# Three edits to the order of weight preparation and of one projection in a two-layer decoder kernel on eight cores

## The chip, the cores and the metric

One Trainium2 chip, all eight cores. The kernel is written by hand: each engine has its own instruction stream, and the streams are tied only by semaphores. No data passes between cores; each core makes 128 of the 1024 tokens of the output and recomputes what it needs of the tokens before them. The metric is the device time of the slowest core, in microseconds (us).

## The reference, cut to what matters

```python
def reference(x, mem, positions, pre_norm_g, post_norm_g, mem_norm_g, w_mem_kv, a_w_in, ...):
    h = x                                            # (1, 1024, 1024) float32
    for layer in range(2):
        xn = rms_norm(h, pre_norm_g[layer])
        mem_n = rms_norm(mem, mem_norm_g[layer])     # 256 memory tokens
        if layer == 0:
            z = xn @ a_w_in[0]
            q_pre, f_pre, i_in, g_main, mq, g_mem = split_cols(z, A_IN_SPLITS)
            o_main = hgrn2_mixer(q_pre, f_pre, i_in, lb_all[0], a_out_norm_g[0]) * silu(g_main)
            o_mem = memory_attention(mq, mem_n, w_mem_kv[0]) * silu(g_mem)
            y = concat([o_main, o_mem]) @ a_w_out[0]
        else:
            kv = rms_norm(h, kv_norm_g) @ w_kv_shared         # the shared keys and values
            k_sh, v_sh = rope(kv[:, :256]), kv[:, 256:]
            z = xn @ b_w_in[0]
            q, g_main, mq, g_mem = split_cols(z, B_IN_SPLITS)
            o_main = sliding_window_sink_attention(rope(q), k_sh, v_sh, b_sinks[0]) * silu(g_main)
            o_mem = memory_attention(mq, mem_n, w_mem_kv[1]) * silu(g_mem)
            y = concat([o_main, o_mem]) @ b_w_out[0]
        h = h + rms_norm(y, post_norm_g[layer])
    return h
```

## The kernel before, in words

**Units.** Every weight matrix is cut into units of 256 rows by 512 columns (512 KB, in SBUF 128 partitions x 1024 floats). There are 108, numbered in the order of their use by `plan()`: 0 to 3 forget gates of the first four heads, 4 to 11 queries `q` (two chunks of four), 12 to 15 values, and so on; 48 to 59 the output projection of layer 0 (`out0`: 48 to 53 for the first 512 columns, 54 to 59 for the others), 60 to 63 `mk1` (memory keys of layer 1), 64 to 67 `bq0` (queries of layer 1, first chunk), 68 to 71 `kv` (shared keys and values), 72 to 75 `bq1`, 76 to 79 `bmq` (memory queries), 80 to 83 `mv1`, up to 107. Here unit 10 stands for the third unit of the second chunk of the queries.

**Three steps per unit.** SyncE loads a unit into a slot (`load`, L849), in order of number, as soon as TensorE has released the unit that held the slot. There are six slots, and eight from unit 54 on. ScalarE makes the upper part, `w_high(first, end)` (L911, `w_hi`, float32r), VectorE the rest, `w_low(first, end)` (L1398, `w_lo` = `w_raw` - `w_hi`). TensorE waits for `w_lo` of the unit (`split`, L329) and adds three products for each block of 128 rows: upper by upper, upper by rest, rest by upper. A product with 512 columns is one matmul.

**The order of the work** is written out by hand in each engine's stream. The calls of `w_high` stand in ScalarE's stream between the other work (norms, exponentials, copies out of PSUM), those of `w_low` in VectorE's, and each engine executes its stream strictly from top to bottom. A unit whose load has not landed holds up everything that stands behind its `w_high` on ScalarE.

**Banks.** Projections go through four banks of PSUM (`Z`); job j uses bank j % 4 and waits until job j - 4 has been read (`job_taken`). Small transposes and attention products go through four others (`S`, `begin`, `turn`, L425).

**Around the queries (units 4 to 11).** TensorE runs `q_job(0)` and `q_job(1)` (L554 to L556), each as two parts of eight blocks; both parts use the chunk's four units, so a unit's `w_lo` is awaited only in the first part. `q_job(1)` meets unit 10 at its block 4. After block 5 comes `kd_turn(1)`, six transposes of the decayed keys of head 1, which waits for VectorE's `decay_keys(1)` (L1503); then unit 11. VectorE's stream there is `w_low(8, 9)`, `f_sums(1)` (three scans), `w_low(9, 10)`, `f_keys(2)` (L1510 to L1513), `w_low(10, 11)`, `decay_keys(1)`, `w_low(11, 12)`. ScalarE's is `w_high(8, 9)`, `f_sigmoid(2)`, `w_high(9, 10)`, `f_decay(1)` (L995, waits for the scans), `w_high(10, 11)`, `kd_copy(0)`, `f_exp(3)`, `w_high(11, 12)`, `f_log(2)` (waits for `f_keys(2)`). After the queries come the values, two jobs at a time; the second pair needs the banks of the last two query jobs, of which VectorE's `q_scale(3)` (L1467, L1468) frees the last.

**Around `out0`.** TensorE makes the first 512 columns for both blocks of 128 tokens (`pair`), then the other 512 columns for block 1 and after it for block 0, both with units 54 to 59, which the second of them releases. In ScalarE's stream `w_high(54, 56)` stands ahead of, and `w_high(56, 62)` behind, the squares of the first two jobs (`y_square`, L1262); in VectorE's `w_low(54, 56)` ahead of, and `w_low(56, 62)` behind, `y_bias` and `y_gain` (L1786, L1795).

**Around the shared keys and values.** `h_turn(1, i)` and `h_turn(0, i)` transpose the new residual stream of block 1 and block 0; ScalarE and VectorE split them into `KHI` and `KLO` (L1285, L1819), those of block 0 just ahead of `w_high(68, 78)` and `w_low(68, 70)`. `pair("kv", ...)` (L805) then makes both blocks, unit by unit: job `kv` for block 0, job `kv` + 1 for block 1. ScalarE copies both results out of PSUM behind `w_high(68, 78)` (`copy_job`, L1166), VectorE rotates both (`k_rotate`, L1881 to L1893) behind `w_low(73, 78)`, and TensorE transposes the rotated keys, `k_turn` (L745, L425), after the last block of `bq1`. ScalarE copies the result to `KTS` behind `w_high(79, 81)`. The first scores (`scores(0, 0)`, L761) stand after block 2 of `bmq` and need `KTS`.

Of the kernel before, what the change touches and what calls it, by code (L numbers as in the profile page):

```python
# [90 lines left out]
JOB, UNIT, UNITS = plan()  # L91
# [21 lines left out]
def build(nc, t):  # L113
    ctx = ExitStack()
    with ctx:
# [216 lines left out]
        def out0_job(w, ch):  # L332

            return JOB["out0"] + (w if ch == 0 else 3 - w)

        def slot_free(eng, u):

# [60 lines left out]
        def side_taken(eng, *names):  # L398

            for name in names:  # L400
                eng.wait_ge(s_side_read[side_use[name] % BANKS], side_use[name] // BANKS + 1)
# [6 lines left out]
        def _(pe):  # L408
# [303 lines left out]
            def pair(name, lhs_hi, lhs_lo, between, ready=None, ch=0, units=4, order=range(KB)):  # L712

                jobs([(JOB[name] + 2 * ch + w, win(lhs_hi, w), win(lhs_lo, w)) for w in range(2)], UNIT[name] + units * ch,
                     between=between, ready=ready, order=order)
# [86 lines left out]

            s_, p_ = scores, p_turn
            single("bq0", 0, {1: [h_turn(0, 0)], 2: [h_turn(0, 1)]}, ready=lambda k: pe.wait_ge(s_blo, k + 1))
            pair("kv", KHI, KLO, {}, ready=lambda k: side_taken(pe, ("h", 1, k // 4), ("h", 0, k // 4)))  # L805
            single("bq1", 0, {1: [bq_turn(0)], 3: [km_turn(1, 0)], 4: [km_turn(1, 1)], 7: [k_turn]})
            single("bmq", 0, {2: [s_(0, 0)], 5: [s_(0, 1)], 7: [bq_turn(1)]})
            pair("mv1", MHI, MLO, {0: [mqb_turn], 1: [s_(1, 0)], 3: [s_(1, 1)], 5: [p_(0, 0)], 6: [p_(0, 1)], 7: [mem_scores(2, 0)]})
# [93 lines left out]
        def _(act):  # L902
# [3 lines left out]
            def w_high(first, end):  # L906

                for u in range(first, end):
                    slot_free(act, u)
                    act.wait_ge(s_w_in[slot(u)], landed(u))  # L910
                    A(w_hi[slot(u)][:, :, :], w_raw[slot(u)][:, :, :], ACT.Copy).then_inc(s_w_hi, 1)  # L911
# [135 lines left out]
            for b in range(2):  # L1047
                if b:
                    turned_copy(0)
                    act.wait_ge(s_q, 4)  # L1050
                    o_copy(0, 0)
                    o_copy(0, 1)
                f_exp(4 * b)
                if b == 0:
                    act.wait_ge(s_lb_diff, 1)
                    A(lbt[:, :, :], lb2[:, :, :], ACT.Exp).then_inc(s_lb_exp, 1)
                f_sigmoid(4 * b)
                if b == 0:
                    f_exp(1)
                    f_log(0)  # L1060
                    f_sigmoid(1)
                    w_high(6, 7)
                    f_decay(0)
                    w_high(7, 8)
                    f_exp(2)
                    f_log(1)
                    w_high(8, 9)
                    f_sigmoid(2)
                    w_high(9, 10)
                    f_decay(1)  # L1070
                    w_high(10, 11)
                    kd_copy(0)
                    f_exp(3)
                    w_high(11, 12)
                    f_log(2)
                    f_sigmoid(3)
                    f_decay(2)
                    kd_copy(1)
                    w_high(12, 13)
                    q_exp(0)  # L1080
                    w_high(13, 14)
                    q_exp(1)
                    f_log(3)
                    w_high(14, 15)
                    q_sigmoid(0)
                    q_sigmoid(1)
                    w_high(15, 16)
                    f_decay(3)
                    kd_copy(2)
                else:  # L1090
                    for h in range(4, HEADS):
                        f_log(h)
                        f_decay(h)
                        if h == 6:
                            w_high(22, 24)
                        if h < 7:
                            f_exp(h + 1)
                            f_sigmoid(h + 1)
                        if h > 4:
                            kd_copy(h - 1)  # L1100
                level(b, 0)
                level(b, 1)
                if b:
                    kd_copy(7)
                    v_copy(1, 0)
                    v_copy(1, 1)
                    level(1, 2)
                    w_high(24, 26)
                    level(1, 3)
                else:  # L1110
                    level(0, 2)
                    w_high(16, 18)
                    v_copy(0, 0)
                    v_copy(0, 1)
                    kd_copy(3)
                    level(0, 3)
                    q_exp(2)
                    q_exp(3)
                level(b, 4)
                if b == 0:  # L1120
                    q_sigmoid(2)
                    q_sigmoid(3)
                v_copy(b, 2)
                v_copy(b, 3)
                for l in range(5, LEVELS):
                    level(b, l)
                v_copy(b, 4)
                v_copy(b, 5)
                q_decay(b)
                w_high(18 + 8 * b, 20 + 8 * b)  # L1130
                v_copy(b, 6)
                v_copy(b, 7)
                w_high(20 + 8 * b, 22 + 8 * b)
                if b == 0:
                    rope_sines()
# [28 lines left out]
            def copy_job(dst, j):  # L1164
                job_full(act, j)
                job_read(A(dst, bank(j), ACT.Copy), j)  # L1166
# [81 lines left out]
            w_high(51, 54)  # L1248
            o_high(2)
            o_high(3)  # L1250
            w_high(54, 56)


            def y_square(w, ch, j):
# [31 lines left out]

            for w in range(2):
                y_square(w, 0, out0_job(w, 0))
            w_high(56, 62)
            y_square(1, 1, out0_job(1, 1))  # L1290
            y_scale(1)
            h_scale(1)
# [44 lines left out]
                side_full(act, ("obT", 2))  # L1337
                A(OBHI[:, 8:OB, :], side(("obT", 2)), ACT.Copy).then_inc(s_ohi, 1)

            copy_job(KV[:, 0, :], JOB["kv"])  # L1340
            copy_job(KV[:, 1, :], JOB["kv"] + 1)
            w_high(78, 79)
            copy_side(QT[:, 0], ("bq", 0))
            for i in range(2):
# [42 lines left out]
        def _(dve):  # L1387
# [234 lines left out]
            for b in range(2):  # L1622
# [5 lines left out]
                if b == 0:  # L1628
# [20 lines left out]
                    w_low(8, 9)  # L1649
                    f_sums(1)  # L1650
                    w_low(9, 10)
                    f_keys(2)
                    w_low(10, 11)
                    decay_keys(1)
                    w_low(11, 12)
                    clamp(FE[1][:, :], s_fe, 4, s_fclamp)
# [194 lines left out]
            w_low(51, 54)  # L1851
            o_low(4, 2)
            o_low(5, 3)
            w_low(54, 56)
            y_bias(0)
            y_gain(0, 0)
            y_bias(1)
            y_gain(1, 0)
            w_low(56, 62)
            y_gain(1, 1)  # L1860
            add_branch(1)
            h_norm(1)
# [20 lines left out]
                return ins, *(a.rearrange("p (n f i) -> p n f i", f=2, i=DH // 2) for a in tmp)  # L1883

            def k_rotate(w):
                job_taken(dve, JOB["kv"] + w)
                if w:
                    dve.wait_ge(s_kr, 1)
                ins, c, s = rotary(KV[:, w, 0:2 * P], (RK[:, 0, :], RK[:, 1, :]), w)
                steps.then(ins)  # L1890
                o = KR[:, w, :].rearrange("p (n f i) -> p n f i", f=2, i=DH // 2)
                TT(o[:, :, 0, :], c[:, :, 0, :], s[:, :, 1, :], ALU.subtract)
                TT(o[:, :, 1, :], c[:, :, 1, :], s[:, :, 0, :], ALU.add).then_inc(s_kr, 1)  # L1893
# [57 lines left out]
            w_low(70, 73)  # L1951
            q_rotate(0)
            w_low(73, 78)
            k_rotate(0)
            k_rotate(1)
            w_low(78, 80)
            q_rotate(1)
            mask(0, 0, 0)
# [166 lines left out]
```

## Time and profile before

| | us |
|---|---|
| median of the runs shown (2: 480.64 to 480.82) | 480.73 |
| the profiled execution, its own time | 479.17 |
| span of its slowest core, core 2 | 477.4 |
| spans of the eight cores | 474.6 to 477.4 |
| TensorE busy on core 2 | 467.7 (98%) |
| VectorE busy | 342.1 (72%) |
| ScalarE busy | 301.2 (63%) |
| mean granted TensorE clock, all cores | 0.997 to 0.999 |

How to read the rows below: PE is TensorE, DVE VectorE, ACT ScalarE, SP SyncE; L1398 is line 1398 of the kernel; times are from the start of the span of the core in question. A row of the timeline has start, duration, engine, line, operation, output <- inputs with shapes and how often, and in square brackets the idle time of the engine just before it and what ended it. Matmuls are pipelined: one of 512 columns follows another every 0.227 us though its row is longer.

### The profile page before, as it was taken

What the parts mean: (1) busy time and instruction counts of PE and PEld (TensorE: products, weight loads), DVE (VectorE), ACT (ScalarE), POOL (GpSimd) and SP (SyncE); (2) the same over time, 40 slices, a digit from 0 to 9 for tenths busy, and PEclk for the clock granted to TensorE, in tenths of its full rate; (3) what the DMA queues carried; (4) which work ended last, traced back from release to release, by engine and by line L of the source; (5) the groups of instructions that cost most, each with busy time, mean ns of one, the idle gap of its engine ahead of it and who ended that gap; (6) DMA issues with size and microseconds to landing.
All of it is one profiled execution on the core that took longest, in us unless ns stands there. A gap on an engine that the chain in (4) does not pass through costs nothing.

```text
span 477.4 us, 7328 instructions; the slowest of 8 cores (474.6 to 477.4 us)
## 1 busy us (share of the span) xinstructions
PE 467.7 (98%) x2820; PEld 386.5 (81%) x2820; DVE 342.1 (72%) x529; ACT 301.2 (63%) x471; POOL 60.9 (13%) x39
## 2 busy tenths in 40 slices
PE   9999999999999999999999999999999999999995
PEld 8887899777888888877888888888868877787673
DVE  1697899989653555689444464768675997887885
ACT  3793878647433445473536595875467876679873
POOL 0000000186800000087900000000000000000000
PEclk9999999999999999999999999999999999999998
DMA  7950554100310004000346665646558777847991
GB/s 178 308 188 1 176 166 135 55 1 1 117 62 0 1 0 142 36 1 1 99 154 225 186 181 173 220 133 183 175 172 253 230 239 244 267 144 209 221 246 64
DMA packets 22517, 66.69 MB, mean 140 GB/s; under 512 B 4179, under 2 KB 4563, under 8 KB 22099
## 3 DMA queue, kind: packets, MB, share of 16 engines
q1 hardware_dynamic: 22483, 66.23, 45.3%
q8 instruction: 23, 0.38, 0.4%
q14 instruction: 11, 0.09, 0.1%
HBM read 65.69 MB, written 0.52 MB: 139 GB/s over the span
## 4 chain that ended last, share of the span: by engine, by line
PE 88%; DVE 7%; ACT 2%; issue 1%; DMA 1%; DVEq 0%; ACTq 0%
PE Z L447 18%; PE Z L449 17%; PE Z L448 17%; PE S L425 4%; PE Z L468 3%; PE Z L470 3%; PE Z L469 3%; PE S L614 2%; DVE w_lo L1398 2%; PE S L578 2%; PE Z L504 2%; PE Z L530 1%; PE Z L527 1%; DMA w_raw<-in_a_out 1%; PE Z L535 1%
## 5 line engine op out<-in xcount | busy, mean ns | idle before, releaser
L1398 DVE TENSOR_TENSOR w_lo<-w_raw,w_hi 128x1024 fp32r<-128x1024 f32 x107 | 130.4, 1251 | 33.4 <-ACT w_hi L911 33.1
L911 ACT ACTIVATE w_hi<-w_raw 128x1024 fp32r<-128x1024 f32 x107 | 109.5, 1054 | 27.6 <-DMA w_raw<-in_a_in 11.7
L447 PE MATMUL Z<-w_hi,XS 128*128 128x512 f32 x192 | 78.8, 410 | 0.5 <-issue 0.5
L449 PE MATMUL Z<-w_hi,XS 128*128 128x512 f32 x192 | 75.1, 391 | 0.0
L448 PE MATMUL Z<-w_lo,XS 128*128 128x512 f32 x192 | 74.9, 390 | 0.0
L2048 POOL TENSOR_TENSOR E<-E,T 128x512 f32<-128x512 f32 x14 | 25.9, 1851 | 174.3 <-ACT E L1024 173.8
L447 PEld LDWEIGHTS Z<-w_hi,XS 128*128 128x128 f32 x192 | 36.1, 188 | 8.0 <-issue 1.1
L449 PEld LDWEIGHTS Z<-w_hi,XS 128*128 128x128 f32 x192 | 36.0, 188 | 7.8
L448 PEld LDWEIGHTS Z<-w_lo,XS 128*128 128x128 f32 x192 | 36.2, 188 | 6.6 <-issue 0.2
L468 PE MATMUL Z<-XS,w_hi 128*128 128x512 f32 x80 | 32.2, 402 | 0.0
L470 PE MATMUL Z<-XS,w_lo 128*128 128x512 f32 x80 | 31.2, 390 | 0.0
L469 PE MATMUL Z<-XS,w_hi 128*128 128x512 f32 x80 | 31.2, 390 | 0.0
L1544 DVE TENSOR_TENSOR E<-CW 128x512 f32<-128x512 f32 x28 | 26.5, 986 | 0.0
L447 PE MATMUL Z<-w_hi,MHI 128*128 128x512 f32 x64 | 26.2, 409 | 0.0
L449 PE MATMUL Z<-w_hi,MLO 128*128 128x512 f32 x64 | 25.0, 391 | 0.0
L448 PE MATMUL Z<-w_lo,MHI 128*128 128x512 f32 x64 | 24.9, 390 | 0.0
L2049 POOL TENSOR_TENSOR E<-E,T 128x512 f32<-128x512 f32 x14 | 24.8, 1773 | 0.0
L1023 ACT ACTIVATE E<-E 128x512 f32<-128x512 f32 x14 | 9.1, 649 | 24.3 <-DVE E L1544 24.3
L447 PE MATMUL Z<-w_hi,BHI 128*128 128x512 f32 x48 | 21.1, 439 | 0.0
L447 PE MATMUL Z<-w_hi,OHI 128*128 128x512 f32 x48 | 19.3, 403 | 1.4 <-DVE w_lo L1398 1.2
L554 PE MATMUL Z<-XS,w_hi 128*128 128x256 f32 x64 | 18.4, 288 | 0.6 <-DVE w_lo L1398 0.6
L449 PE MATMUL Z<-w_hi,BLO 128*128 128x512 f32 x48 | 18.9, 393 | 0.0
(309 smaller groups left out, 1002.2 us busy)
## 6 DMA issues: line engine op xcount, KB each, us to landing
w_raw<-in_a_in SPq DMA_DIRECT2D x39, 512.0 KB, 4.0
w_raw<-in_b_in SPq DMA_DIRECT2D x24, 512.0 KB, 4.4
w_raw<-in_mem_kv SPq DMA_DIRECT2D x16, 512.0 KB, 4.7
w_raw<-in_a_out SPq DMA_DIRECT2D x12, 512.0 KB, 3.8
w_raw<-in_b_out SPq DMA_DIRECT2D x16, 256.0 KB, 6.0
x_raw<-in_x SPq DMA_DIRECT2D x7, 512.0 KB, 12.4
w_raw<-in_kv SPq DMA_DIRECT2D x4, 512.0 KB, 4.5
w_raw<-in_b_out SPq DMA_DIRECT2D x4, 512.0 KB, 7.6
```

What stands on the lines that cost most here:

```text
L425: ins = nc.tensor.transpose(out[:, i * P:(i + 1) * P], b, ident[:, :])
L447: mm(bank(j), hi(k), wh, start=(n == 0), stop=False)
L448: mm(bank(j), hi(k), wl, start=False, stop=False)
L449: ins = mm(bank(j), lo(k), wh, start=False, stop=end)
L468: mm(bank(j + half), wh, xhi[half][:, k, :], start=(k == 0), stop=False)
L469: mm(bank(j + half), wh, xlo[half][:, k, :], start=False, stop=False)
L470: ins = mm(bank(j + half), wl, xhi[half][:, k, :], start=False, stop=(k == KB - 1))
L911: A(w_hi[slot(u)][:, :, :], w_raw[slot(u)][:, :, :], ACT.Copy).then_inc(s_w_hi, 1)
L1398: TT(w_lo[slot(u)][:, :, :], w_raw[slot(u)][:, :, :], w_hi[slot(u)][:, :, :].bitcast(F32), ALU.subtract)\
L1544: ins = TT(e, c[:, :, :, f, :], c[:, :, :, 1, 0:1].to_broadcast([P, 2, n, half]), ALU.subtract)
L2048: GT(e[:, :, 0, :], e[:, :, 0, :], first[:, :, 0, :], ALU.mult)
L2049: GT(e[:, :, 1, :], e[:, :, 1, :], second[:, :, 1, :], ALU.mult).then_inc(s_hat, 1)
```

## The change

The new helper `kv_job(w)` gives job `kv` to block 1 and job `kv` + 1 to block 0. Instead of one pair, the shared keys and values are projected as two jobs, block 1 with all four units, then block 0 with the same four, which this second job releases; each waits only for its own block's `h` transposes. Copies and rotations follow that order. On ScalarE, `w_high` of unit 10 moves ahead of `f_decay(1)`, and `w_high` of units 56 and 57 ahead of the squares. On VectorE, `w_low` of unit 10 moves ahead of `f_keys(2)`, and `w_low` of unit 56 ahead of `y_bias` and `y_gain`.

```diff
+        def kv_job(w):
+
+            return JOB["kv"] + 1 - w
+
...
-            pair("kv", KHI, KLO, {}, ready=lambda k: side_taken(pe, ("h", 1, k // 4), ("h", 0, k // 4)))
+            for w in (1, 0):
+                jobs([(kv_job(w), win(KHI, w), win(KLO, w))], UNIT["kv"], last=(w == 0),
+                     ready=lambda k: side_taken(pe, ("h", w, k // 4)))
...
                     f_sigmoid(2)
-                    w_high(9, 10)
+                    w_high(9, 11)
                     f_decay(1)
-                    w_high(10, 11)
                     kd_copy(0)
...
-            w_high(54, 56)
+            w_high(54, 58)
...
                 y_square(w, 0, out0_job(w, 0))
-            w_high(56, 62)
+            w_high(58, 62)
...
-            copy_job(KV[:, 0, :], JOB["kv"])
-            copy_job(KV[:, 1, :], JOB["kv"] + 1)
+            copy_job(KV[:, 1, :], kv_job(1))
+            copy_job(KV[:, 0, :], kv_job(0))
...
                     w_low(9, 10)
+                    w_low(10, 11)
                     f_keys(2)
-                    w_low(10, 11)
                     decay_keys(1)
...
-            w_low(54, 56)
+            w_low(54, 57)
             y_bias(0)
...
-            w_low(56, 62)
+            w_low(57, 62)
...
             def k_rotate(w):
-                job_taken(dve, JOB["kv"] + w)
-                if w:
+                job_taken(dve, kv_job(w))
+                if w == 0:
                     dve.wait_ge(s_kr, 1)
...
             w_low(73, 78)
+            k_rotate(1)
             k_rotate(0)
-            k_rotate(1)
             w_low(78, 80)
```

## Rows read from the trace of the kernel before

**Rows 1.** The page, core 2: busy time of each engine, share of the span.
```profile
PE 467.7 (98%) x2820; PEld 386.5 (81%) x2820; DVE 342.1 (72%) x529; ACT 301.2 (63%) x471; POOL 60.9 (13%) x39
```
**Rows 2.** Spans and granted clocks by core, core 0.
```profile
core 0: 477.3 us, clock 0.998
```
**Rows 3.** Timeline of core 2, TensorE: around units 10, 11, the values, 56, 59.
```profile
70.43 0.28 PE L556 MATMUL Z<-XS,w_lo 128*128 128x256 f32 x1
71.30 0.39 PE L554 MATMUL Z<-XS,w_hi 128*128 128x256 f32 x1 [0.59 <-DVE w_lo L1398]
...
73.41 0.36 PE L554 MATMUL Z<-XS,w_hi 128*128 128x256 f32 x1
...
92.89 0.47 PE L447 MATMUL Z<-w_hi,XS 128*128 128x512 f32 x1 [0.49 <-issue]
...
350.01 0.50 PE L447 MATMUL Z<-w_hi,OHI 128*128 128x512 f32 x1 [0.27 <-DVE w_lo L1398]
...
355.30 0.50 PE L447 MATMUL Z<-w_hi,OHI 128*128 128x512 f32 x1 [0.91 <-DVE w_lo L1398]
```
**Rows 4.** Timeline of core 2, VectorE: units 9, 10 and 11, and `q_scale(3)`.
```profile
67.46 1.20 DVE L1398 TENSOR_TENSOR w_lo<-w_raw,w_hi 128x1024 fp32r<-128x1024 f32 x1
...
70.03 1.22 DVE L1398 TENSOR_TENSOR w_lo<-w_raw,w_hi 128x1024 fp32r<-128x1024 f32 x1
71.17 0.95 DVE L1503 TENSOR_TENSOR KP<-KP,CP 128x768 f32<-128x768 f32 x1
72.05 1.23 DVE L1398 TENSOR_TENSOR w_lo<-w_raw,w_hi 128x1024 fp32r<-128x1024 f32 x1
...
92.37 0.42 DVE L1468 TENSOR_TENSOR T<-Z,R 128x256 f32<-128x256 f32 x1
```
**Rows 5.** Load of unit 10 on core 2: its issue, and its time to landing.
```profile
L849 SPq DMA_DIRECT2D w_raw<-in_a_in x1: 328/328/328, 62.9 to 62.9; - x1
...
DMA to landing us min/median/max: 5.2/5.2/5.2
```
**Rows 6.** Timeline of core 0: ScalarE, upper part of unit 10.
```profile
70.05 1.06 ACT L911 ACTIVATE w_hi<-w_raw 128x1024 fp32r<-128x1024 f32 x1 [0.25 <-DMA w_raw<-in_a_in]
```
**Rows 7.** Timeline of core 0, VectorE: units 9, 11 and 59.
```profile
68.84 1.20 DVE L1398 TENSOR_TENSOR w_lo<-w_raw,w_hi 128x1024 fp32r<-128x1024 f32 x1
...
73.80 1.23 DVE L1398 TENSOR_TENSOR w_lo<-w_raw,w_hi 128x1024 fp32r<-128x1024 f32 x1 [0.30 <-ACT w_hi L911]
...
354.71 1.23 DVE L1398 TENSOR_TENSOR w_lo<-w_raw,w_hi 128x1024 fp32r<-128x1024 f32 x1 [0.74 <-ACT w_hi L911]
```
**Rows 8.** The chain that ended last, core 2: start, duration, step; unit 59.
```profile
347.05 5.79 DMA w_raw<-in_a_out
```
**Rows 9.** Timeline of core 2, ScalarE: squares of `out0`.
```profile
346.38 0.60 ACT L1262 ACTIVATE YT<-Z 128x512 f32<-128x512 f32 x1 [2.38 <-PE Z L449]
```
**Rows 10.** Timeline of core 2, TensorE: first block of `kv`, `k_turn`, first scores.
```profile
383.54 0.47 PE L447 MATMUL Z<-w_hi,KHI 128*128 128x512 f32 x1 [0.25 <-issue]
...
401.34 0.60 PE L425 MATMUL S<-ident,KR 128*128 128x128 f32 x4
...
403.96 1.13 PE L761 MATMUL S<-KTS,QT 64*128 64x256 f32 x8
```
**Rows 11.** Timeline of core 2, VectorE: units 68 to 72; the last step of the rotated keys.
```profile
382.12 5.76 DVE L1398 TENSOR_TENSOR w_lo<-w_raw,w_hi 128x1024 fp32r<-128x1024 f32 x5
...
397.86 0.28 DVE L1893 TENSOR_TENSOR KR<-RK 128x128 f32<-128x128 f32 x1
```
**Rows 12.** Timeline of core 2, ScalarE, the copy to `KTS`.
```profile
402.68 0.58 ACT L1170 ACTIVATE KTS<-S 128x512 f32<-128x512 f32 x1
```
**Rows 13.** Loads of units 77 and 80 on core 2: issue and time to landing.
```profile
L849 SPq DMA_DIRECT2D w_raw<-in_b_in x1: 328/328/328, 389.3 to 389.3; - x1
...
DMA to landing us min/median/max: 3.6/3.6/3.6
...
DMA to landing us min/median/max: 5.6/5.6/5.6
```

## The prediction

> **What bounds the kernel now.** I read the page first, then the spans by core, then the timeline wherever TensorE waits, and last who it waits for. TensorE is busy 98% of core 2's span [rows 1]; no other engine comes near. So only what makes TensorE wait, or wait less, can move the time. The change adds and removes no instruction: 16 blocks of `kv`, three products each for two blocks of tokens, stay 96 matmuls. All its effects are in waits.
>
> Core 2's waits in the places of the change are these [rows 3]. Unit 10: the matmul before started at 70.43, one of 256 columns follows after 0.12, so block 4 was due at 70.55 and came at 71.30: 0.75 us, idle 0.59 of it. Second pair of the values: restart at 92.89 after an idle 0.49. Unit 56: restart at 350.01, idle 0.27; with the slower first matmul (0.34 to the next instead of 0.227) and the loading before it some 0.43 in all. Unit 59: idle 0.91, at 355.30. First block of `kv`: idle 0.25, at 383.54 [rows 10]. Whoever only adds what the edits aim at gets 0.75 + 0.43 = 1.18 us less. Each of these has to be followed to what ends the wait behind it. And it is the slowest cores that count: core 2 with 477.4 and core 0 with 477.3 [rows 2].
>
> **Unit 10, no gain: what is late next.** Without the wait block 4 starts at 70.55 and `kd_turn(1)` is due two blocks (1.44 us) later, at 71.99. It needs `decay_keys(1)`, which VectorE ends at 71.17 + 0.95 = 72.12 in either order, as the same instructions stand ahead of it. Unit 11 needs its `w_lo`, which ends at 72.05 + 1.23 = 73.28; TensorE started it at 73.41 [rows 3, 4]. So the 0.75 us come back as a wait ahead of unit 11, and at most 0.1 is left. Even that 0.1 is lost: the second pair of the values restarts 0.10 after `q_scale(3)` ends (92.37 + 0.42 = 92.79; 92.89) [rows 3, 4], so there VectorE's stream sets the time, and TensorE's arrival does not.
>
> **Unit 10, a loss: what `w_high` now waits for.** The load of unit 10 was issued at 62.9 and took 5.2 us: landed at 68.1 [rows 5]. Before, ScalarE came to it after `f_decay(1)`, when it had just landed. Now `w_hi` can't start before about 68.15; it takes 1.06 [rows 6] and ends at 69.2. Queued behind it on ScalarE are `f_decay(1)`, `kd_copy(0)`, `f_exp(3)` and `w_high(11, 12)`; all have slack, since `f_decay(1)` is needed only by `decay_keys(1)`. Queued behind `w_lo` of unit 10 on VectorE is everything. VectorE is done with unit 9 at 67.46 + 1.20, with overlap 68.6 [rows 4], and would have gone on to `f_keys(2)`. Now it idles until 69.2: a slip of 0.65 us for `f_keys(2)`, `decay_keys(1)` (end 72.75), `w_lo` of unit 11 (73.9) and so on. I found no place before `q_scale(3)` where it is made good: where VectorE waits there, it waits for ScalarE's answer to its own scans or clamps, which slips with it. So the pair of values restarts at 93.55, and from there on TensorE, the bound, is 0.65 late. On core 0 `w_hi` of unit 10 already waited for its load before, and started at 70.05 [rows 6]; it can start no sooner, so `w_lo` starts at 71.1, where unit 9 was done at 68.84 + 1.20, with overlap 69.95: a slip of 1.15. Unit 11's `w_lo` had an idle 0.30 ahead of it there [rows 7], which absorbs that much: 0.8 us remain. Bounds: nothing (-0.1 to 0) where the load lands 0.6 us earlier, 1.2 us where none of the slip on core 0 is absorbed. I take 0.65 on core 2 and 0.8 on core 0.
>
> **Units 56 and 57, no gain on the slowest cores.** ScalarE idled 2.38 us ahead of the first square [rows 9], so two steps of 1.06 fit in and the squares stay on time; VectorE's step of 1.22 lies in the same hole. The 0.43 us of unit 56 go. But unit 59 comes three units later. On core 2 its load is issued at 347.05, when the first pair ends, and takes 5.79 us [rows 8]; then 1.06 and 1.23 of preparation, and TensorE restarts at 355.30. None of this starts sooner because unit 56 does, as the load waits for the slot of unit 53, released ahead of unit 56. TensorE is there 0.43 sooner and waits 0.43 more. On core 0 `w_lo` of unit 59 ends at 354.71 + 1.23 = 355.94 [rows 7] and TensorE went on at 356.0 without a wait: it can't go on sooner either. Bounds: 0 to -0.43 (where the load lands half a microsecond sooner). I take 0.
>
> **`kv` block by block: no gain, some loss.** Its start (383.54) waits for `w_lo` of unit 68, the first of the five from 382.12 (1.15 apart; ends 383.34) [rows 10, 11], and this stands behind the `h` work of both blocks in both streams. So block 1 can't start sooner. Units 69 to 71 are now wanted every 1.36 us (6 matmuls of 0.227) instead of 2.72; VectorE makes one per 1.15, so they are in time. What changes is the release: 68 to 71 were free 2.7, 5.4, 8.2 and 10.9 us after the start, now 6.8, 8.2, 9.5 and 10.9. The loads of 76, 77 and 78 go out 4.1, 2.7 and 1.4 us later. `bmq` itself doesn't mind, but `w_high(68, 78)` holds up the copies of `KV`, and `w_low(73, 78)` the rotations. Unit 77 was issued at 389.25 and landed 3.6 us later [rows 13], at 392.85; the rotated keys were ready at 397.86 + 0.28 = 398.14 [rows 11], 5.3 us after that. Now: issue 391.97, plus a landing time L, plus 5.3. `k_turn` is due at 401.34 [rows 10] and needs them by 401.25: it is late if L is over 4.0; my estimate of the point is 4.25, as part of the 5.3 was VectorE still busy with the units ahead. The nearest rows are 3.6 for the same unit and 5.6 for unit 80 [rows 13]; with four loads 1.36 us apart I take the middle, 4.6, and get 0.35 to 0.6; I take 0.35. Bounds 0 and 1.35. The path to `KTS` slips too: its copy ended at 403.26 [rows 12], the scores start at 403.96 [rows 10]. I reckon some 1.0 us later, so it asks for no more than `k_turn` does. Behind, ScalarE and VectorE have idle stretches before the softmax, so nothing is added there.
>
> The Trainium skill (HBM Reference, Specifications) gives a core about 358 GB/s when both cores of its pair stream. By it 512 KB every 1.36 us (385 GB/s) is a little more than one can have, 1.46 us each, and unit 77 would land 0.1 us later than alone: the loss would be 0.45 instead of 0.35, and no run so far shows the difference.
>
> **Sum.** Core 0: 477.3 + 0.8 + 0 + 0.35 = 478.45. Core 2: 477.4 + 0.65 + 0 + 0.35 = 478.4. The slowest core is 1.05 longer. The profiled execution's own time was 479.17, its span 477.4 and 1.77 around it; the sum gives 480.2 on that scale. The median of the runs shown is 1.56 higher, 480.73; there I expect 481.8.
>
> **Rivals.**
> First, the unit 10 load doesn't hurt, because in most executions it lands before 67.5, or VectorE has slack before `q_scale(3)` that I missed. For: it is a matter of half a microsecond on core 2. Against: core 0 is worse still. Then only `k_turn` remains: 480.73 + 0.35 = 481.1.
> Second, on the other side: faster. The place is unit 59's load on the slowest cores. If it lands 0.5 us sooner than the 5.79 [rows 8], the 0.43 of unit 56 is kept there; it decides once unit 10's load and L are below their points as well, or they eat it. Then 480.73 - 0.43 = 480.3. The Trainium skill (Perfetto Trace Analysis, Optimization Strategy) says to look for the gaps on the engine that bounds and make their dependencies start sooner; read as a sum of gaps it would give 1.18 less, 479.55. Against it [rows 3, 4, 8]: behind each of the two gaps another dependency is already late.
> Third, more slower: the delay at `kv` is the upper bound, L = 5.6, 1.35 us, and the scores follow it; 480.73 + 0.8 + 1.35 = 482.9.
> Fourth, the edits do nothing that reaches the slowest core: 480.7.
>
> **How the numbers follow.** Forecast 481.8: 0.45. First rival 0.2, second 0.15, third 0.1, fourth 0.1. Leaving out half of the second and a third of the third, the range is 480.2 to 482.9. All cases lie within 2% (9.6 us), which is about what a measurement of this kernel can tell from no change; so faster 0.01, same 0.98, slower 0.01.
>
> **What would show it.** Unit 10: its `w_hi` right behind unit 9's load wait, ending after 69 on even cores, an idle of VectorE ahead of `w_lo` of unit 10, none of TensorE there, one ahead of `kd_turn(1)` and unit 11, and the values' second pair restarting 0.1 after `q_scale(3)`, at about 93.5 on core 2. Unit 56: no wait; unit 59: a longer one (about 1.3 on core 2). `kv`: start with `w_lo` of unit 68; unit 77 issued 8.4 us after it; `k_turn` late by some tenths behind L1893. I am wrong if the restart after `q_scale(3)` comes as early as before on cores 0 and 2, if unit 59 no longer waits, or if `k_turn` waits for nothing.

## The result, and the profile after

The change makes the kernel slower: 482.57 us (median of 20 runs) against 480.16 (19 runs on the same chip), a ratio of 1.0045 with a 95% interval of 1.0034 to 1.0056. That is 2.2 us more, 1.6 to 2.7. The forecast was 1.05 more; the sign and the places were right, one size was not. The medians here and below are over all runs, also the few in which the cores of a die have a lower clock and the time is 4 to 14% longer, while the ratios leave those out and so are not the quotients of the medians.

The spans of the profiled execution, its own time 482.53:

```profile
core 0: 479.8 us, clock 0.997
core 1: 476.5 us, clock 0.999
core 2: 480.8 us, clock 1.000
...
PE 468.5 (97%) x2820; PEld 385.9 (80%) x2820; DVE 341.9 (71%) x529; ACT 300.6 (63%) x471; POOL 61.0 (13%) x39
```

The first lines are spans by core, the last is from the page (core 2). TensorE has the same 2820 matmuls as before and is as busy [rows 1]; the time is in waits. The mean clock of core 2 was 0.997 before and is 1.000 here, so the clock does not make this core slower.

Who TensorE waited for on core 2 (engine, line, what it waited for, us in total, times, longest):

```profile
PE S L429 <- DVE KR L1898: 1.6, 1, 1.6
PE S L497 <- DVE SQ L1446: 1.3, 1, 1.3
PE Z L508 <- DVE eps_c L1407: 1.1, 1, 1.1
PE Z L451 <- DVE w_lo L1403: 1.1, 1, 1.1
PE S L429 <- DVE KP L1508: 0.6, 1, 0.6
```

The longest wait is `k_turn` (L429 on `KR`), which waited for nothing before. The second, in the sums of squares at the start, stands ahead of every edit, and so isn't the change's: when the loads of the start land differs from execution to execution. Core 2 entered `q_job(1)` at 67.67 before and at 69.88 in this execution, 2.2 of the 3.4 us by which its two spans differ. So two spans are not to be compared as a whole. What can be compared is the time between two matmuls that every execution has. For the following table such distances were taken from each core's timeline: start of `q_job(1)` to the first matmul of the values' second pair; start of unit 54 to the first block of `kv`; that to `k_turn`; `k_turn` to the first block of `out1`; and how long the load of unit 77 took. Mean and range over the eight cores of the profiled execution:

```
                   queries              out0 to kv           kv to k_turn         to out1   unit 77's load
before             25.26 (25.16-25.58)  35.85 (35.48-36.68)  17.82 (17.80-17.84)  52.58     4.16 (3.56-4.92)
after              25.46 (25.15-26.37)  35.78 (34.93-36.45)  19.24 (18.76-20.21)  52.55     5.73 (5.25-6.69)
queries only       25.77 (25.16-26.38)  35.80                17.82                52.52     4.11
out0 only          25.19 (25.16-25.23)  35.93 (34.93-36.87)  17.83                52.52     4.45
kv only            25.24 (25.14-25.64)  35.83                19.16 (17.97-20.31)  52.60     5.66 (4.47-6.80)
first two parts    25.39 (25.15-25.96)  35.76                17.82                52.52     4.60
copies first       25.55                35.93                17.82 (17.79-17.84)  52.74     5.34 (4.15-6.04)
late release       25.22                35.80                20.24 (18.99-21.23)  53.49     6.74 (5.50-7.73)
keys ahead         25.57                35.93                17.82 (17.81-17.84)  52.88     5.40
kv, keys ahead     25.20                35.64                17.82 (17.81-17.84)  53.01     5.54
ScalarE half       25.19 (25.17-25.26)  35.81                17.82                52.52     4.09
VectorE half       26.03 (25.99-26.06)  35.76                17.81                52.52     4.05
eight slots at 48  25.51 (25.19-26.59)  34.90 (34.90-34.91)  17.81                52.52     4.17
and q_scale(3)     24.61 (24.52-24.84)  34.90 (34.90-34.91)  17.81                52.52     4.01
```

**Unit 10.** TensorE of core 2 around the queries, 56 to 59 and `kv`, to be read beside [rows 3, 10]:

```profile
72.77 0.32 PE L558 MATMUL Z<-XS,w_hi 128*128 128x256 f32 x1
...
75.02 0.88 PE L429 MATMUL S<-ident,KP 128*128 128x128 f32 x6 [0.63 <-DVE KP L1508]
76.15 0.39 PE L558 MATMUL Z<-XS,w_hi 128*128 128x256 f32 x1 [0.26 <-DVE w_lo L1403]
95.70 0.47 PE L451 MATMUL Z<-w_hi,XS 128*128 128x512 f32 x1 [0.54 <-issue]
357.73 0.50 PE L451 MATMUL Z<-w_hi,OHI 128*128 128x512 f32 x1 [1.06 <-DVE w_lo L1403]
385.90 0.47 PE L451 MATMUL Z<-w_hi,KHI 128*128 128x512 f32 x1
405.48 0.66 PE L429 MATMUL S<-ident,KR 128*128 128x128 f32 x4 [1.62 <-DVE KR L1898]
```

Block 4 of `q_job(1)` (72.77) has no wait. The wait has moved to `kd_turn(1)` and to unit 11, and the pair of values restarts at 95.70. VectorE and ScalarE there, core 2 again [rows 4]:

```profile
71.42 1.23 DVE L1403 TENSOR_TENSOR w_lo<-w_raw,w_hi 128x1024 fp32r<-128x1024 f32 x1 [0.57 <-ACT w_hi L917]
...
74.01 0.95 DVE L1508 TENSOR_TENSOR KP<-KP,CP 128x768 f32<-128x768 f32 x1
...
95.19 0.41 DVE L1473 TENSOR_TENSOR T<-Z,R 128x256 f32<-128x256 f32 x1
```
```profile
70.32 1.06 ACT L917 ACTIVATE w_hi<-w_raw 128x1024 fp32r<-128x1024 f32 x1 [0.89 <-DMA w_raw<-in_a_in]
```

ScalarE waits 0.89 us for the load, VectorE 0.57 for ScalarE with `f_keys(2)` queued behind, and the restart is 0.1 after the end of `q_scale(3)` (95.19 + 0.41), as before. From the start of `q_job(1)` it took 25.81 us on core 2, 25.21 before: 0.60 more.

**Unit 59.** No wait at 56, one of 1.06 at 59, where [rows 3] has 0.27 and 0.91.

**The keys.** ScalarE and VectorE of core 2, beside [rows 11, 12], and the load of unit 77 beside [rows 13]:

```profile
397.82 1.06 ACT L917 ACTIVATE w_hi<-w_raw 128x1024 fp32r<-128x1024 f32 x1 [5.21 <-DMA w_raw<-in_b_in]
400.50 1.06 ACT L917 ACTIVATE w_hi<-w_raw 128x1024 fp32r<-128x1024 f32 x1 [1.62 <-DMA w_raw<-in_b_in]
401.47 1.07 ACT L1171 ACTIVATE KV<-Z 128x512 f32<-128x512 f32 x2
...
406.69 0.63 ACT L1175 ACTIVATE KTS<-S 128x512 f32<-128x512 f32 x1
```
```profile
401.60 1.23 DVE L1403 TENSOR_TENSOR w_lo<-w_raw,w_hi 128x1024 fp32r<-128x1024 f32 x1 [1.45 <-ACT w_hi L917]
...
405.13 0.28 DVE L1898 TENSOR_TENSOR KR<-RK 128x128 f32<-128x128 f32 x1
```
```profile
L855 SPq DMA_DIRECT2D w_raw<-in_b_in x1: 328/328/328, 394.3 to 394.3; - x1
DMA to landing us min/median/max: 6.1/6.1/6.1
```

ScalarE stands idle for 5.21 and 1.62 us in front of units 76 and 77. The first result of `kv` has lain ready in PSUM since about 391.4 and the second since about 396.9 (5.4 and 10.9 us after the start), and both copies stand behind these two steps. Unit 77 is issued 8.4 us after the start of `kv`, as forecast, but takes 6.1 us and not 4.6. `k_turn` follows the last step of the rotation (405.13 + 0.28) at once, 19.6 us after the start of `kv` instead of 17.8.

### The profile page after: what moved, and what is told of

It reads as the page before. It is cut to its first block, busy times and chain, and to the rows that moved or that the text cites. A ratio compares the mean times of both kernels' runs of the same rounds, so it can differ in the third digit from the quotient of the medians.

```text
span 480.8 us, 7335 instructions; the slowest of 8 cores (475.4 to 480.8 us)
## 1 busy us (share of the span) xinstructions
PE 468.5 (97%) x2820; PEld 385.9 (80%) x2820; DVE 341.9 (71%) x529; ACT 300.6 (63%) x471; POOL 61.0 (13%) x39
## 4 chain that ended last, share of the span: by engine, by line
PE 84%; DMA 7%; DVE 4%; SPq 2%; ACT 2%; issue 1%; DVEq 0%; ACTq 0%
PE Z L451 18%; PE Z L453 16%; PE Z L452 16%; PE S L429 4%; DMA x_raw<-in_x 4%; PE Z L472 4%; PE Z L474 4%; PE Z L473 4%; PE S L618 2%; PE S L582 2%; DVE SQ L1420 1%; DMA w_raw<-in_b_in 1%; PE Z L830 1%; PE Z L831 1%; PE Z L832 1%; DMA w_raw<-in_a_out 1%
## 5 line engine op out<-in xcount | busy, mean ns | idle before, releaser
L452 PE MATMUL Z<-w_lo,BHI 128*128 128x512 f32 x48 | 18.8, 392 | 0.0
```

The source lines that it names most:

```text
L452: mm(bank(j), hi(k), wl, start=False, stop=False)
```

## The experiments

All times are against runs of the kernel before on the same chip; us are the ratio times its median.

**The parts, one by one.** The first three kernels are the kernel before with one part of the diff each, the fourth has the first two parts.

```diff
-                    w_high(9, 10)
+                    w_high(9, 11)
                     f_decay(1)
-                    w_high(10, 11)
...
                     w_low(9, 10)
+                    w_low(10, 11)
                     f_keys(2)
-                    w_low(10, 11)
```

> Only the edit of unit 10, in both streams. My theory: VectorE now waits for the load of unit 10 ahead of f_keys(2). Start of q_job(1) to restart of the values' second pair, 25.2 us before, 25.2 to 26.4 by core, mean near 25.4; time +0.2 to +0.6 us (480.4 to 480.8 where before is 480.16). Rival (the wait at unit 10 is simply gone): 24.5 us and -0.7. Rival (the edit changes nothing): 25.2 everywhere.

Measured: 479.78 against 479.58, ratio 0.9996 (0.9981 to 1.0011), -0.2 us (-0.9 to +0.5). The distance is 25.16 to 26.38 us: five of the eight cores lose 0.3 us or more against 25.2, a sixth (core 0, 25.35) loses 0.15, two lose nothing, and none gains. So the rival of a simple gain falls by the trace: 24.5 was seen on no core. The theory's mechanism is there, but the time doesn't show it: most of +0.2 to +0.6 lies within the interval, and so does nothing. Two cores of this run show the two cases on VectorE, core 6 and core 1:

```profile
67.23 1.20 DVE L1397 TENSOR_TENSOR w_lo<-w_raw,w_hi 128x1024 fp32r<-128x1024 f32 x1
69.54 1.23 DVE L1397 TENSOR_TENSOR w_lo<-w_raw,w_hi 128x1024 fp32r<-128x1024 f32 x1 [1.12 <-ACT w_hi L911]
70.69 1.01 DVE L1509 SCALAR_TENSOR_TENSOR KP<-FE,oml,FT 128x768 f32<-128x768 f32 x1
...
68.82 2.33 DVE L1397 TENSOR_TENSOR w_lo<-w_raw,w_hi 128x1024 fp32r<-128x1024 f32 x2
71.07 1.01 DVE L1509 SCALAR_TENSOR_TENSOR KP<-FE,oml,FT 128x768 f32<-128x768 f32 x1
```

On core 6 VectorE idles 1.12 us between units 9 and 10 and `f_keys(2)` starts that much later; on core 1 both units run back to back.

```diff
-            w_high(54, 56)
+            w_high(54, 58)
...
-            w_high(56, 62)
+            w_high(58, 62)
...
-            w_low(54, 56)
+            w_low(54, 57)
...
-            w_low(56, 62)
+            w_low(57, 62)
```

> Only the edit of units 56 and 57. My theory: no wait at 56, the longer one at 59; start of unit 54 to the first block of kv 35.5 to 36.7 us before, mean 35.85; now 35.1 to 36.5, mean near 35.7; time -0.3 to +0.1. Rival (a gain of 0.43 on every core): mean 35.4, time -0.43.

Measured: 480.01, ratio 1.0004 (0.9994 to 1.0015), +0.2 us (-0.3 to +0.7). Three cores had 34.93 to 34.97, the full gain; four had 36.6 to 36.9. On core 0 TensorE then waits only at unit 59:

```profile
355.87 0.50 PE L447 MATMUL Z<-w_hi,OHI 128*128 128x512 f32 x1 [1.58 <-DVE w_lo L1398]
```

The mean, 35.93, is no lower than before, so the gain of 0.43 on every core is refuted: where the load of unit 59 is late it is eaten whole.

```diff
-            pair("kv", KHI, KLO, {}, ready=lambda k: side_taken(pe, ("h", 1, k // 4), ("h", 0, k // 4)))
+            for w in (1, 0):
+                jobs([(kv_job(w), win(KHI, w), win(KLO, w))], UNIT["kv"], last=(w == 0),
+                     ready=lambda k: side_taken(pe, ("h", w, k // 4)))
```

> Only the keys and values block by block. The theory that the trace of the change gives: units 76 to 79 are loaded 1.36 us apart, unit 77 lands 5.2 to 6.7 us after its issue and not 4.6, and k_turn is late by it: first block of kv to k_turn 18.8 to 20.2 us on the cores, before 17.8; time +1.2 to +1.8 us. Rival (my prediction's size, 0.35): 18.2 and +0.35. Rival (the loss of the change is elsewhere, in the two edits of units): +0.0 to +0.3.

Measured: 482.22, ratio 1.0049 (1.0033 to 1.0066), +2.3 us (1.6 to 3.2). `k_turn` came 17.97 to 20.31 us after the start, on the mean 19.16, 1.34 late. The prediction's size falls: 0.35 was forecast. The third part by itself costs as much as the whole change; the slowest cores' share is above the mean of 1.34, up to 2.5.

> The change without its third part: both edits of units, keys and values as a pair as before. If the parts add up, the sum of the first two experiments, -0.1 to +0.6 us. If the loss sits in the third part it is gone here: within 0.6 of before. If the edits of units carry it: +1.5 to +2.2.

Measured: 480.5, ratio 1.0013 (1.0000 to 1.0026), +0.6 us (0.0 to 1.25). So the first two parts cost something or next to nothing, and the third the rest. The parts add up within their intervals.

**Why the third part costs.** First, the whole change with the copies and rotations ahead of the two units whose loads are late:

```diff
             h_high(0, 0)
             h_high(0, 1)
-            w_high(68, 78)
+            w_high(68, 76)
...
             copy_job(KV[:, 1, :], kv_job(1))
             copy_job(KV[:, 0, :], kv_job(0))
-            w_high(78, 79)
+            w_high(76, 79)
...
-            w_low(73, 78)
+            w_low(73, 76)
             k_rotate(1)
             k_rotate(0)
-            w_low(78, 80)
+            w_low(76, 80)
```

> The whole change, but on ScalarE the two copies of KV stand ahead of the upper parts of units 76 and 77, and on VectorE both rotations ahead of their lower parts. My theory: k_turn is late only because copies and rotations queue behind the load of unit 77. Then first block of kv to k_turn is 17.8 us again although unit 77 still lands over 5 us after its issue, and the time is that of the change without its third part, 0 to +0.6 us against before. Rival (the loads' crowding itself delays TensorE, or the split jobs do): 18.8 to 20 us, +1.2 to +2.

Measured: 481.57 against 480.07, ratio 1.0043 (1.0026 to 1.0060), +2.1 us (1.2 to 2.9). Half the theory holds: with unit 77 still 5.34 us on its way, `k_turn` is in time on all cores (17.79 to 17.84). The time that the theory gave, 0 to +0.6, does not hold: the kernel is as slow as the whole change. The profile shows part of the reason, on core 1:

```profile
402.09 0.60 PE L429 MATMUL S<-ident,KR 128*128 128x128 f32 x4
...
405.45 0.92 PE L765 MATMUL S<-KTS,QT 64*128 64x256 f32 x6 [0.67 <-ACT KTS L1175]
```

`k_turn` doesn't wait, but the scores do, for the copy to `KTS`, which stands behind the upper parts of units 79 and 80. The queue had moved on. So the next kernel has that copy ahead too:

```diff
-            w_high(79, 81)
             copy_side(KTS[:, :, :], ("k",))
-            w_high(81, 84)
+            w_high(79, 84)
```

> The whole change with the copies of KV and the rotations ahead of units 76 and 77, and now also the copy of KTS ahead of the upper parts of units 79 and 80. Theory: in the fifth experiment the queue had only moved on, to KTS, where TensorE waited up to 0.67 us behind those loads; with KTS ahead too nothing waits: k_turn 17.8 us after the first block of kv, k_turn to the first block of out1 52.5 us on every core, time as without the third part, 0 to +0.8 us. Rival (the crowded loads cost something that no wait at the keys shows): +1.2 to +2.9, as in the fifth.

Measured: 481.15 against 479.55, ratio 1.0030 (1.0013 to 1.0046), +1.4 us (0.6 to 2.2). `k_turn` at 17.82; to `out1` 52.82 to 53.24, not the 52.5 foretold: now a later product of scores waits a little for the copy of the memory queries, on core 2:

```profile
416.41 0.92 PE L765 MATMUL S<-KTS,QT 64*128 64x256 f32 x6 [0.22 <-ACT MQB L1175]
```

The time lies between the two theories' and its interval meets both. It has the edits of the units in it, so the same was run without them:

> The third part alone, copies, rotations and KTS ahead of the loads as in the run before. Theory: the block-by-block order by itself costs nothing, -0.2 to +0.3 us, against +2.3 in the third experiment. Rival: +1 or more.

Measured: 480.01, ratio 1.0007 (0.9993 to 1.0021), +0.3 us (-0.3 to +1.0), with 17.82 to `k_turn` on every core and 0.3 to 1.2 us of later waits. This is the clean pair: third part alone, 1.0049; third part with three copies and the rotations ahead of late units, 1.0007. The intervals don't meet. Some 2 us of the loss come from copies and rotations that stand behind the loads, and the block-by-block order by itself costs at most 1.0, within its interval nothing.

To see whether the order of the two jobs is needed for the loss at all, the pair was kept and only its units released as late as the change releases them:

```diff
+                    elif freed and n in freed:
+                        release(freed[n], ins)
-                    elif last and k % 2 == 1:
+                    elif last and not freed and k % 2 == 1:
                         release(u, ins)
...
+            jobs([(JOB["kv"] + w, win(KHI, w), win(KLO, w)) for w in range(2)], UNIT["kv"],
+                 ready=lambda k: side_taken(pe, ("h", 1, k // 4), ("h", 0, k // 4)),
+                 freed={n: UNIT["kv"] + n - 4 for n in (4, 5, 6)})
```

> The kernel before, keys and values still a pair, but units 68 to 70 are released as late as in the change: after 30, 36 and 42 of the 48 matmuls of the first kind of row, 6.8, 8.2 and 9.5 us after the start. Theory (late release, crowded loads, queued copies): k_turn at 18.8 to 20.2 us as in the change, +1.2 to +1.8 us. Rival (the order of the two jobs costs it): 17.8 us and +0.0.

Measured: 482.71 against 480.07, ratio 1.0060 (1.0045 to 1.0076), +2.9 us (2.2 to 3.6); `k_turn` at 18.99 to 21.23 us. On core 2:

```profile
402.62 0.66 PE L425 MATMUL S<-ident,KR 128*128 128x128 f32 x4 [3.26 <-DVE KR L1897]
```

The rival falls: with the pair kept, the late release alone makes `k_turn` late. The loss is even larger than in the change, for two reasons. Unit 77 landed still later in this execution (6.74 on the mean, 7.73 at most); why, with the issues at the same times, is open. And on four cores the clock fell at the end of the wait or behind it. On core 2 these rows follow `k_turn`; the last is a stretch with the busy times of PE, its weight loads, VectorE, ScalarE and GpSimd, the granted clock (here 0.50), the busy share of the DMA engines and the GB/s:

```profile
405.01 0.63 PE L447 MATMUL Z<-w_hi,BHI 128*128 128x512 f32 x1
405.43 0.63 PE L448 MATMUL Z<-w_lo,BHI 128*128 128x512 f32 x1
...
403.90:407.30 3.40, 3.40 (x11) 2.29 (x11) 2.90 (x5) 3.40 (x5) 0.00 (x0) 0.50 0.71 225
```

Matmuls of 512 columns follow each other every 0.42 us here, at the lower of the clock's two levels (1.2 GHz). Cores 0, 2, 5 and 7 had waited 2.7 to 3.3 us at `k_turn`; their clock was at half for 3.4 to 6.8 us, from between 0.8 us before and 1.3 us after `k_turn` on, and they took 54.1 to 55.3 us to `out1`. The other four waited 1.0 to 2.1 us, kept the full clock and took 52.6. So a part of this loss, 1.5 to 2.8 us on those four cores, is the clock. In the profile after the longest wait at `k_turn` was 2.2 us, and no core's clock fell there.

**The mean core and the slowest one.** The timed runs that the ratios rest on list the span of every core. In us against the kernel before in the same rounds, with the distances of the profile (four columns of the table above, summed) beside them:

```
                   mean core, timed   slowest core, timed   mean core, profile
kv only            +1.6               +2.5                  +1.3
copies first       +0.5               +2.1                  +0.5
keys ahead         +0.6               +1.6                  +0.7
kv, keys ahead     +0.3               +0.3                  +0.2
late release       +1.9               +3.0                  +3.2
eight slots at 48  -0.9               -0.7                  -0.8
and q_scale(3)     -1.7               -1.8                  -1.7
```

So the fifth experiment's copies did what the theory said on the mean core: 1.1 us of the 1.6 are gone. What stays is that the slowest core lies further from the mean, 3.1 us instead of 1.6 in the kernel before. A part of that may be the clock: in the third experiment the slowest core's mean clock was 0.9955 against 0.9974 before, which on 478 us is, as an estimate, 0.9 us; in the fifth it was 0.9968 against 0.9987. No profile of those two kernels caught such a stretch in the middle of a core's span, so this is not shown.

**Which half of the edit of unit 10 costs.** One kernel has only ScalarE's half of it, one only VectorE's; neither was timed in rounds, so the distances decide.

> Of the edit of unit 10 only ScalarE's half. Theory: VectorE meets unit 10 where it did before, behind f_keys(2), and idles for no load: start of q_job(1) to the restart of the values' second pair 25.2 us on every core whose load lands before 2.3 us after that start. Rival (ScalarE's wait for the load delays f_decay(1) and all behind): up to 26.4.

> Of the edit of unit 10 only VectorE's half. Theory: the upper part still stands behind f_decay(1), so VectorE waits for it on every core, about 0.7 us: 25.8 to 26.0 us. Rival: 25.2.

With ScalarE's half the distance is 25.17 to 25.26 on all cores, as in the kernel before. But this execution doesn't test the rival: unit 10's load landed before `q_job(1)` began on every core (by 0.1 to 1.5 us), and for such landings the whole edit costs at most 0.15 too. What this half costs when the load is late stays open. With VectorE's half it is 25.99 to 26.06 on all cores, 0.8 more, as on core 2:

```profile
67.74 1.20 DVE L1398 TENSOR_TENSOR w_lo<-w_raw,w_hi 128x1024 fp32r<-128x1024 f32 x1
69.68 1.22 DVE L1398 TENSOR_TENSOR w_lo<-w_raw,w_hi 128x1024 fp32r<-128x1024 f32 x1 [0.74 <-ACT w_hi L911]
70.83 1.01 DVE L1510 SCALAR_TENSOR_TENSOR KP<-FE,oml,FT 128x768 f32<-128x768 f32 x1
```

So an idle of 0.74 us on VectorE here comes out whole as 0.8 at the restart of the values: nothing between absorbs it. Here VectorE waits for the upper part, which still stands behind `f_decay(1)`, and not for the load. That bears out the prediction's claim that this stretch is VectorE's, and speaks against the rival that it has slack.

**What stood behind the two waits.** Two kernels go for the causes that the prediction names behind the waits at units 56 and 10. The first has the second part of the change, and the two further slots come into use at unit 48 (loads into them still wait until the gates are done, as before):

```diff
-WIDER = 54
+WIDER = 48
```

> The second part of the change, and the eight slots begin with unit 48 instead of 54, so that units 54 and 55 go to the two new slots and unit 59 is loaded into that of unit 51, about 6 us sooner. Theory (behind the wait at unit 56 stood the load of unit 59): no wait at either; start of unit 54 to the first block of kv 34.9 us on every core (before 35.85 on the mean), time -0.9 to -1.5 us on the slowest cores. Rival (something else is late behind it): 35.5 and more, -0.3 to 0.

Measured: 478.82 against 480.07, ratio 0.9986 (0.9968 to 1.0005), -0.7 us (-1.5 to +0.2). The distance is 34.90 or 34.91 on every core; TensorE waits neither at 56 nor at 59. By the trace the mean core gains 0.95 in this stretch. The time agrees with it, but its interval doesn't exclude that nothing was gained.

```diff
-                dif(b, 0)
                 if b == 0:
                     q_scale(3)
+                dif(b, 0)
```

> As the one before, and on VectorE q_scale(3) ahead of the differences of level 0, 1.2 us sooner. Theory (the restart of the values' second pair waits for q_scale(3)): q_job(1) to that restart 24.5 to 24.6 us instead of 25.2, and the time another 0.6 us less, -1.5 to -2.1 against before. Rival (another bank or a diagonal is late next): 25.0 and more, or the 0.6 us come back by the start of unit 54.

Measured: 477.89, ratio 0.9965 (0.9953 to 0.9977), -1.7 us (-2.3 to -1.1). The distance at the queries is 24.52 to 24.84, 0.65 less than before on the mean, and none of it is lost behind: from the restart to unit 54 it is 253.86 against 254.04. This kernel is faster than both the one before and the one after the change. Of the waits around the change, TensorE keeps one, at unit 10 (core 3, its slowest):

```profile
73.53 0.39 PE L554 MATMUL Z<-XS,w_hi 128*128 128x256 f32 x1 [0.64 <-DVE w_lo L1398]
```

## Why the prediction was right, and where its size was wrong

**Unit 10, no gain:** held. The wait went to `kd_turn(1)` (0.63) and unit 11 (0.26), and the restart stayed 0.1 behind `q_scale(3)`, on every core of every kernel up to the one that moves it.

**Unit 10, a loss:** the mechanism held. Five of the profiles have the whole edit, 40 cores in all. Count the landing of unit 10's load from the start of `q_job(1)`: on the 19 cores where it is later than -0.2 the distance is 25.46 us plus that landing, to within 0.01, and on the 21 others it is 25.14 to 25.23. Each tenth by which the load is later there costs a tenth. The size on core 2 (0.65 forecast, 0.60 measured) came out. That on core 0 (0.8) did not show on core 0, which has 25.18 and no loss in the profile after, because its load had landed 0.6 us before `q_job(1)` began and not 0.9 after. Where a load did land 0.91 after it, the distance is 26.37 with the edit (core 6) and 25.58 without (core 0 before): 0.79 more, as forecast. The loss belongs to the execution and not to a core, nor to the even cores, as the prediction had it. On the mean of eight cores it is 0.2 in the profile after and 0.5 with this part alone; the timed run of that part can't tell it from nothing.

**Units 56 and 57:** held. The wait at 56 is gone and the one at 59 longer (1.06 on core 2, 1.58 on core 0 with this part alone), and the time of this part alone is the same within its interval (ratio 1.0004). The earlier slots take both away, which shows that the load behind was the reason.

**`kv` block by block:** the start didn't move (the first block still follows unit 68), the issue of unit 77 was 8.4 us after it as reckoned, the copies queued behind it. The step that failed is the term for L, the landing time of unit 77: 4.6 us taken, 0.35 late. Measured were 5.25 to 6.69 us, 5.73 on the mean, and `k_turn` 0.9 to 2.4 late, 1.4 on the mean. The point from which lateness begins was nearly right: on core 2 the issue came 8.43 us after the start and the load took 6.08, and from its landing to the end of the last rotation it was 5.0 on every core; with 0.06 more to `k_turn` that is 19.6. `k_turn` in time is 17.82, so lateness begins at an L of 17.82 - 8.43 - 5.0 - 0.06 = 4.3, where 4.25 was estimated. The upper bound of L (5.6, from unit 80) lies just under the measured mean, and the third rival had this size for `kv` (1.35). With 1.4 in place of 0.35 the sum would have been 2.1, the measured 2.2. That they agree so well is partly luck: the sum takes 0.65 to 0.8 for the queries, where the mean core lost 0.2, and nothing for what the slowest core loses above the mean.

The trace of the kernel before held nearer rows for L than the two that the prediction took. Units 62, 63 and 64 are issued there after a pause and 1.36 us apart, as 76, 77 and 78 are after the change. On core 2, issue and time to landing of the three:

```profile
L849 SPq DMA_DIRECT2D w_raw<-in_mem_kv x1: 328/328/328, 358.3 to 358.3; - x1
DMA to landing us min/median/max: 3.7/3.7/3.7
...
L849 SPq DMA_DIRECT2D w_raw<-in_mem_kv x1: 328/328/328, 359.7 to 359.7; - x1
DMA to landing us min/median/max: 5.3/5.3/5.3
...
L849 SPq DMA_DIRECT2D w_raw<-in_b_in x1: 328/328/328, 361.1 to 361.1; - x1
DMA to landing us min/median/max: 6.4/6.4/6.4
```

Unit 63, second as unit 77 is now, took 4.8 to 5.7 us on the eight cores, 5.1 on the mean. Taken for L, that gives a `k_turn` 0.8 late instead of 0.35, as an estimate.

The Trainium skill's share of HBM for a core of a pair (HBM Reference, Specifications (TRN2), about 358 GB/s) would, as an estimate, put 1.46 us between the landings of 512 KB and lengthen unit 77's by 0.1. The trace agrees in that the loads get less than the 385 GB/s they ask for: 320 GB/s on core 2 from 398 to 403 us. The size does not follow from it: unit 77 lands 2.7 us behind unit 76, issued 1.36 apart, and 77 to 79 land 1.25 apart.

**The rivals.** "The load doesn't hurt and 0.35 remains" falls with the third experiment. The faster one falls: unit 59's load ate the 0.43. The fourth, that nothing reaches the slowest core, falls with the interval. The third, with L at its upper bound, comes nearest: it has 2.15 more, measured are 2.2, and the prediction gave it 0.1. That the measured 482.57 lies inside the range owes something to luck: 2.2 more than 480.73, the time before that the prediction starts from, is 482.9, the range's very end. **Open:** why in the kernel with the copies first and in the one with the keys ahead the slowest core loses 1.0 to 1.5 us more than the mean core, while their profiles show the waits of the mean core alone; the whole change without its third part, and the third part with the keys ahead, do not widen the spread by more than 0.4. How the loss of the slowest core comes out of late loads on eight cores was not shown.

## What to carry to other kernels

Moving a step ahead in an in-order stream puts everything that it waits for ahead of all that it overtakes; before doing it, look up when its load lands, not only when its consumer wants it. A wait on the bounding engine is worth only its distance to the next thing that is late behind it: unit 59's load behind unit 56, `q_scale(3)` behind unit 10. The kernel that removed those had the gain. And whoever uses a buffer for longer delays its next load and bunches the loads: take their landing time from bunched loads of the trace, and keep copies that the bounding engine needs out of the queue behind them.

## What the runs showed of the hardware that was not expected

Of several loads issued 1.36 us apart after a pause, the second already takes longer than the first. The kernel before shows it too, with units 62 to 64 above. After the change, units 76 to 79 go out at 7.1, 8.4, 9.8 and 11.2 us after the start of `kv`. On all eight cores unit 76 takes 3.2 to 4.8 us and unit 77 1.2 to 3.4 us longer than it; 78 and 79 keep about the level of 77. Before, with 2.7 us between issues, 77 takes no longer than 76 to within 0.4. On core 2 after the change:

```profile
L855 SPq DMA_DIRECT2D w_raw<-in_b_in x1: 328/328/328, 393.0 to 393.0; - x1
DMA to landing us min/median/max: 4.8/4.8/4.8
```

Two loads of 512 KB in flight at once thus take 4.8 and 6.1 us, on another core 3.3 and 6.7. The last two figures of a stretch say how busy the DMA engines are and what they move. On core 2, the first row is before, the other two are after:

```profile
389.00:398.00 9.00, 9.00 (x45) 7.43 (x44) 8.79 (x16) 5.09 (x7) 0.00 (x0) 1.00 0.64 194
...
395.00:398.00 3.00, 3.00 (x14) 2.46 (x14) 0.75 (x1) 0.17 (x1) 0.00 (x0) 1.00 0.95 332
398.00:403.00 5.00, 5.00 (x29) 4.18 (x28) 2.63 (x3) 3.38 (x5) 0.00 (x0) 1.00 1.05 320
```

So the bunched loads find the engines fully busy, where they stood idle for a third of the time before. How much of it is due to the other core of a pair wasn't told apart.

Another is the clock after a long wait: after 2.7 to 3.3 us without matmuls at `k_turn` (late release) it was at half for 3.4 to 6.8 us on four cores, and after 1.0 to 2.3 us it stayed at full on the others, in the change and with the third part alone. The cost was 1.5 to 2.8 us on top of the wait.

A smaller one: the first block of `kv` now follows the end of unit 68's `w_lo` by 0.10 us on all cores, before by 0.21. It then waited for one more semaphore; that this is the reason wasn't tried.
